# Modulation blocks of the second MLP summed on VectorE; positions loaded as rows

### What is the reference?

```python
c_act = jax.nn.silu(c)                                   # 1 x 1024
for i in range(DEPTH):                                   # DEPTH = 2
    mod = (c_act @ ada_w[i] + ada_b[i])[:, None, :]      # ada_w: 2 x 1024 x 6144
    sh1, sc1, g1, sh2, sc2, g2 = jnp.split(mod, 6, axis=-1)
    h = rms_norm(x, norm_mix_g[i]) * (1 + sc1) + sh1
    ...
    x = x + g1 * y
    h = rms_norm(x, norm_mlp_g[i]) * (1 + sc2) + sh2
    x = x + g2 * sq_relu_mlp(h, mlp_w1[i], mlp_w2[i])
```

### Which lines change?

Blocks 18 to 21 are accumulated on VectorE like most others, then summed by PE (`sum_mods`), read by ScalarE (`mod_rows`) and turned by PE (`turn_mods`). In the first MLP VectorE's steps 2 and 5 hold two modulation blocks, the others one, written out in place of a loop; blocks 20 and 21 go behind the fourth unit of blocks 2 to 5 of the block-sparse stage, one half each. Positions are loaded as two rows of 128 and turned into columns by PE.

```diff
-    ADA_PE = [[0, 2, 1, 3], [18, 19, 20, 21]]
+    ADA_PE = [0, 2, 1, 3]
+    ADA_STEP = {1: [12], 2: [13, 14], 3: [15], 4: [16], 5: [17, 18], 6: [19]}
...
+            nc.gpsimd.dma_start(pos_i[:, :], pos_d[0, :].rearrange("(b p) -> b p", p=P)).then_inc(pos_in, 16)
...
-            with nc.allow_non_contiguous_dma(reason="256 numbers"):
-                nc.gpsimd.dma_start(pos_i[:, :], pos_d[0, :].rearrange("(b p) -> p b", p=P)).then_inc(ang_in, 16)
...
-            for l, first, end in ((0, 5, 12), (1, 0, 7)):
+            for l, first, end in ((0, 5, 12), (1, 0, 12)):
                 with pool.Fori(first, end) as n:
                     for half in range(2):
                         pool.wait_ge(ada_mac, 8 * n + 8 * ada_turn(12 * l - 1) + 4 * (half + 1))
                         load(l, n, half)
...
# PE, first norm
                 pe.wait_ge(c_ok, 1)
+                pe.wait_ge(pos_ok, 1)
+                tr(ps[:, 4, KC:KC + TB], pos_f[:, :], eye[0:TB, 0:TB]).then_inc(pos_T, 1)
...
+                pe.wait_ge(pos_cp, 1)
                 ada_cols(0, 4)
...
# PE, block-sparse stage
-                for i in range(4):
-                    for half in range(2):
-                        sides[1 + i][1 + half] = lambda i=i, half=half: rows(i, half)
-                sides[5][1] = lambda: ada_cols(7, 1, 12)
+                sides[5][1] = lambda: sum_mods(3, 0)
+                sides[5][2] = lambda: turn_mods(3, 1)
...
# ScalarE, block-sparse stage
-                    tasks.setdefault((n + 2, 3), []).append(lambda n=n: ada_out(4 + n))
...
-                tasks[5, 3] = [lambda: read_v(0), lambda: ada_out(7)]
+                tasks[5, 3] = [lambda: read_v(0)]
+                tasks[6, 1] = [lambda: mod_rows(3, 0)]
...
# VectorE, block-sparse stage (the clearing of a bank, zero_rows, is dropped)
                     tasks[n + 2, 2] = [lambda n=n: scale(n)]
+                    tasks[n + 2, 3] = [lambda n=n: ada(20 + n // 2, n % 2)]
...
# VectorE, MLP
+                    for j in range(1, NJ - 1):
+                        places = [1, 3] if j == NJ - 2 else [5, 7] if len(ADA_STEP[j]) == 1 else [2, 4, 6, 7]
+                        halves = [(b, half) for b in ADA_STEP[j] for half in range(2)]
+                        step(8 * j + base + 8, j, more=j < NJ - 2, adas=dict(zip(places, halves)))
```

More of the change, by code:

```diff
@@ L114, in trunk_kernel @@
         dec = sb("dec", [P, GH, NCH])
-        pos_i = sb("pos_i", [P, TB], I32)
+        pos_i = sb("pos_i", [TB, P], I32)
         trig = sb("trig", [P, 2, TB * HD // 2])
@@ L175, in trunk_kernel @@
         inv_f = area(14 * K1 + 384, HD // 2)
+        pos_f = area(12 * K1, P)[0:TB]
         c_rows = area(2 * K1, P)[0:KC]
         ada_pre = [area((4 + 2 * i) * K1, KC // 2, COLS) for i in range(4)]
-        mod_row = area(13 * K1, COLS)
-        ada_row = [area(13 * K1, 2, COLS)[0:97], area(10 * K1, 2, COLS)[0:97]]
+        mod_row = area(10 * K1, COLS)
+        late_acc = area(10 * K1 + 512, 2, COLS)
+        ada_row = area(13 * K1, 2, COLS)[0:97]
         ps = ctx.enter_context(nc.psum_tensor("ps", [P, 8, COLS], F32))
@@ L196, in trunk_kernel @@
         x_in = [sem(f"x_in{i}") for i in range(TB)]
-        ang_in = sem("ang_in")
+        ang_in, pos_in, pos_ok, pos_T, pos_cp = (sem("ang_in"), sem("pos_in"), sem("pos_ok"), sem("pos_T"),
+                                                 sem("pos_cp"))
         tab_in, con_in = sem("tab_in"), sem("con_in")
@@ L244, in trunk_kernel @@
         N_VEC = 3 + 2 * DEPTH
-        ADA_FIRST = ADA_PE[0]
+        ADA_FIRST = ADA_PE
         SETS_SILU_SIN, SETS_LN_EXP = "silu_and_others", "natural_log_exp_and_others"
         def ada_turn(b):
-            return b - 8 if isinstance(b, int) and b > ADA_PE[1][-1] else b - 4
+            return b - 4
         N_PAIRS = [0, 4, 12, 20]
@@ L265, in acc_slot, with acc_of @@
             return (b + 4) % ADA_ACC
+        def acc_of(b):
+            return late_acc[:, b - 18] if b in (18, 19) else ada_acc[:, acc_slot(b)]
         def in_bank(n, tb):
@@ L347, in _ @@
                         load(l, n, half)
-            with pool.Fori(7, 11) as n:
-                for half in range(2):
[L350 to L354, removed]
         @block.sync
@@ L497, in sum_mods @@
                 for i in range(4):
-                    z = mm(ps[32 * i:32 * i + 32, bank, :], ones[:, 0:32], ada_acc[:, acc_slot(b0 + i)],
+                    z = mm(ps[32 * i:32 * i + 32, bank, :], ones[:, 0:32], acc_of(b0 + i),
                            start=True, stop=True)
@@ L529, in ada_cols @@
                 for q in range(4):
-                    z = mm(ps[:, bank, c0 + q:c0 + q + 1], ada_row[i // 4][:, i % 2, q * P:(q + 1) * P],
+                    z = mm(ps[:, bank, c0 + q:c0 + q + 1], ada_row[:, i % 2, q * P:(q + 1) * P],
                            sel[0:97, :], start=True, stop=True)
@@ L808, in gate1 @@
                         fin_gate(16 + i, 2 + i)
[L810 to L816, removed]
                 def turn_rot(n):
@@ L971, in ada_out @@
                     act.wait_ge(col_T, i - 1)
-                A(ada_row[i // 4][:, i % 2], ps[0:97, (6, 7, 0, 1, 0)[min(i, 4)], :], ACT.Copy).then_inc(row_ok, 1)
+                A(ada_row[:, i % 2], ps[0:97, (6, 7, 0, 1)[i], :], ACT.Copy).then_inc(row_ok, 1)
             def modulate_tile(v, tb, quarters):
@@ L1277, in ada @@
             def ada(b, half, acc=None):
-                acc = ada_acc[:, acc_slot(b)] if acc is None else acc
+                acc = acc_of(b) if acc is None else acc
                 t = ada_turn(b)
@@ L1307, in mods @@
                 l, s = v // 2, v % 2
[L1308 to L1313, removed]
+                dve.wait_ge(mod_T, v)
+                m = ps[:, bank, :].rearrange("p (q i r) -> p i q r", q=4, i=4)[:, :, :, 0]
                 at = C_AB + (4 * l + 2 * s) * KC
@@ L1376, in first_norm @@
                     scaled(0, tb)
+                    if tb == 0:
+                        dve.wait_ge(pos_in, 16)
+                        V.tensor_copy(pos_f[:, :], pos_i[:, :]).then_inc(pos_ok, 1)
                 angles()
@@ L1392, in first_norm @@
                     lo_at(u)
-            def zero_rows():
-                dve.wait_ge(a_ok, A_NORM[2] + 8)
-                V.memset(ps[:, 0, :], 0.0).then_inc(set_up, 1)
             def norm(v):
@@ L1663, in hidden, with step @@
                                         m_hi[:, 2 * b:2 * b + 2].bitcast(F32), ALU.subtract).then_inc(m_ok, 1)
-                def step(u0, j, first=False, more=True, ada_b=None, ada_slot=None):
-                    for c in range(4):
+                def step(u0, j, first=False, more=True, adas={}):
+                    for c in range(8 if more else 4):
                         lo(u0 + c, c)
@@ L1669, in step @@
                             hidden(j, u0 - 4, first)
[L1670 to L1676, removed]
+                        if c in adas:
+                            ada(*adas[c])
                 for u in range(4):
@@ L1682, in mlp @@
                 b = 12 * l + 11
[L1683 to L1688, removed]
+                step(base + 8, 0, first=True, adas={5: (b, 0), 7: (b, 1)})
+                if l == 0:
+                    for j in range(1, NJ - 1):
+                        places = [1, 3] if j == NJ - 2 else [5, 7] if len(ADA_STEP[j]) == 1 else [2, 4, 6, 7]
+                        halves = [(b, half) for b in ADA_STEP[j] for half in range(2)]
+                        step(8 * j + base + 8, j, more=j < NJ - 2, adas=dict(zip(places, halves)))
+                else:
+                    with dve.Fori(1, NJ - 2) as j:
+                        step(8 * j + base + 8, j)
+                    step(base + 8 * NJ - 8, NJ - 2, more=False)
                 for c in range(4):
@@ L1709, in angles @@
                 H2 = HD // 2
-                dve.wait_ge(ang_in, 32)
+                dve.wait_ge(ang_in, 16)
+                dve.wait_ge(pos_T, 1)
                 pos = stat[:, 188:190]
-                link(V.tensor_copy(pos, pos_i[:, :]))
+                V.tensor_copy(pos, ps[:, 4, KC:KC + TB]).then_inc(pos_cp, 1)
+                dve.wait_ge(pos_cp, 1)
                 for tb in range(TB):
@@ L1760, in _ @@
                     norm(2)
-                    zero_rows()
                     moba()
```

### What did one profiled run look like?

One profiled execution on the slowest core, in us unless ns is written; L12 is line 12 of the kernel. 1 busy time (PEld: TensorE's weight loads), 2 busy tenths in 40 slices (PEclk: granted clock), 3 DMA queues, 4 the chain that ended last, 5 costly groups with the idle time before them and its releaser, 6 DMA issues.

```text
span 677.8 us, 9677 instructions
## 1 busy us (share of the span) xinstructions
PE 637.7 (94%) x3554; PEld 523.0 (77%) x3554; DVE 470.1 (69%) x706; ACT 342.0 (50%) x584; POOL 42.0 (6%) x66
## 2 busy tenths in 40 slices
PE   4799999898999999999998999989989999999997
PEld 2457865676889998999776766667778998899885
DVE  3448999977787877787977756674768754555455
ACT  3346533547744444444568546474675434443450
POOL 3120001000000000000000001000000000000000
PEclk9599999999999999999999999999999999999999
DMA  8999688765598877887927857751448565556501
GB/s 273 355 388 389 223 307 290 262 208 178 175 319 306 294 262 254 303 314 252 343 90 238 310 197 248 249 187 48 139 128 319 184 196 189 183 189 199 193 19 63
DMA packets 59965, 156.98 MB, mean 232 GB/s; under 512 B 2804, under 2 KB 3296, under 8 KB 59936
## 3 DMA queue, kind: packets, MB, share of 16 engines
q1 hardware_dynamic: 48032, 112.41, 48.0%
q0 software_dynamic: 11904, 44.19, 19.1%
HBM read 155.54 MB, written 1.05 MB: 231 GB/s over the span
## 4 chain that ended last, share of the span: by engine, by line
PE 75%; DVE 11%; ACT 7%; issue 3%; DMA 2%; SPq 0%; ACTq 0%; DVEq 0%
PE ps L456 15%; PE ps L458 14%; PE ps L457 14%; PE ps L616 8%; PE ps L615 8%; PE ps L614 8%; DVE w_lo L1271 3%; PE ps L522 2%; DMA arena<-in_ada_w_dram 2%; DVE ada_acc L1289 2%; ACT arena L983 2%; ACT w_hi L920 2%; PE ps L530 1%; ACT arena L942 1%; PE ps L537 1%
## 5 line engine op out<-in xcount | busy, mean ns | idle before, releaser
L1271 DVE TENSOR_TENSOR w_lo<-w_raw,w_hi 128x1024 fp32r<-128x1024 f32 x192 | 232.0, 1221 | 140.2 <-ACT w_hi L920 140.0
L920 ACT ACTIVATE w_hi<-w_raw 128x1024 fp32r<-128x1024 f32 x192 | 200.9, 1057 | 216.6 <-PE ps L458 111.1
L456 PE MATMUL ps<-w_hi,a_hi 128*128 128x512 f32 x288 | 120.2, 417 | 18.7 <-DVE a_lo L1427 14.9
L614 PE MATMUL ps<-a_hi,w_hi 128*128 128x256 f32 x448 | 126.9, 283 | 0.0
L616 PE MATMUL ps<-a_hi,w_lo 128*128 128x256 f32 x448 | 126.8, 283 | 0.0
L615 PE MATMUL ps<-a_lo,w_hi 128*128 128x256 f32 x448 | 126.8, 283 | 0.0
L458 PE MATMUL ps<-w_hi,a_lo 128*128 128x512 f32 x288 | 114.2, 397 | 0.0
L457 PE MATMUL ps<-w_lo,a_hi 128*128 128x512 f32 x288 | 114.0, 396 | 0.0
L456 PE MATMUL ps<-w_hi,m_hi 128*128 128x512 f32 x256 | 100.3, 392 | 0.0
L457 PE MATMUL ps<-w_lo,m_hi 128*128 128x512 f32 x256 | 99.8, 390 | 0.0
L458 PE MATMUL ps<-w_hi,m_lo 128*128 128x512 f32 x256 | 99.7, 389 | 0.0
(11 more groups left out here) (181 smaller groups left out, 511.5 us busy)
## 6 DMA issues: line engine op xcount, KB each, us to landing
w_raw<-in_mlp_w_dram SPq DMA_DIRECT2D x64, 1024.0 KB, 5.5
ada_raw<-in_ada_w_dram POOLq DMA_DIRECT2D x40, 1024.0 KB, 6.6
w_raw<-in_gla_w_in_dram SPq DMA_DIRECT2D x12, 1024.0 KB, 15.5
w_raw<-in_moba_w_in_dram SPq DMA_DIRECT2D x12, 1024.0 KB, 8.1
ada_raw<-in_ada_w_dram SPq DMA_DIRECT2D x4, 1024.0 KB, 14.5
arena<-in_ada_w_dram SPq DMA_DIRECT2D x4, 1024.0 KB, 15.3
w_raw<-in_gla_w_out_dram SPq DMA_DIRECT2D x4, 1024.0 KB, 7.9
w_raw<-in_moba_w_out_dram SPq DMA_DIRECT2D x4, 1024.0 KB, 5.3
```

The costliest lines, as they stand in the source:

```text
L456: mm(out, hi, w_hi[:, slot, wc], start=first, stop=False)
L614: mm(o, w_hi[:, u, w], a_hi[:, a, :], start=u == 0 and k == 0, stop=False)
L920: A(w_hi[:, c % SPLIT], w_raw[:, c // 2, c % 2], ACT.Copy).then_inc(hi_made, 1)
L1271: V.tensor_tensor(w_lo[:, c % SPLIT], w_raw[:, c // 2, c % 2], w_hi[:, c % SPLIT].bitcast(F32), ALU.subtract).then_inc(lo_made, 1)
```

### How long did it take before?

| | |
|---|---|
| time, median of 3 (lowest to highest) | 679.52 us (678.77 to 680.21) |
| the profiled execution's own time | 679.52 us |
| span of the profiled execution | 677.8 us |
| PE busy | 637.7 us (94%) |
| VectorE (DVE) busy | 470.1 us (69%) |
| ScalarE (ACT) busy | 342.0 us (50%) |
| granted PE clock, mean | 0.984 |
| HBM read | 155.54 MB, 231 GB/s over the span |
| chain that ended last | PE 75%, DVE 11%, ACT 7%, issue 3%, DMA 2% |

### Did it help?

About level: a run takes 0.29% more time than it did.

| | before | after |
|---|---|---|
| time, median of 15 (lowest to highest) | 678.8 us (676.43 to 680.36) | 680.6 us (678.36 to 682.4) |
| ratio after to before, 95% interval | | 1.0029 (1.0016 to 1.0043) |
| span of the profiled execution | 677.8 us | 678.9 us |
| PE busy | 637.7 us | 628.5 us |
| VectorE (DVE) busy | 470.1 us | 491.3 us |

The account below looks back on a forecast made before the run. TensorE was taken to have the least slack in the block-sparse stage, fed by VectorE and ScalarE through four split buffers. 679.5 - 7 + 8 + 1.5 - 0.3 was put at about 681.5 us, range 676.5 to 685.5.

Parts of the forecast that it names:

- The gain of the blocks: Block-sparse stage, blocks 1 to 4: period falls from 15.9 to 14.4 us, together giving back about 7 us.
- The loss in the last block: Last projected block: PE's sum waits for VectorE's last half, made after its fourth subtraction; about 8 us lost.
- The first MLP: Two steps hold two modulation blocks; VectorE about 23.5 us, loads about 1.08 of the window, mostly hidden; 1.5 us charged.
- The positions: Kernel start: positions loaded as rows save perhaps 0.3 us, since other loads end last there.
- The way to a faster kernel: Block-sparse stage: VectorE runs ahead into the last block, blocks gain 2.9 us each, first MLP hides additions; about 674 us.

### Why was the prediction right, and which terms were mis-sized?

The prediction was 681.5 us, 2.0 more than the 679.5 it set out from (its terms as written add up to 681.7), and 680.6 us were measured, against 678.8 us before. It said that the block-sparse stage would give back in its last block what its earlier blocks had gained, and that the first MLP would lose a little. Both were so. The main cause of the outcome is the place of the last half of modulation, for which PE waited 7.2 us in the last block: with the same four halves one block earlier, and nothing else altered, that wait was gone and the kernel took 670.3 us, 0.9895 of the time before, where the change as made took 1.0029. That the number came so close is in part luck: the gain and the loss of the block-sparse stage were both put too low, and the two misses nearly cancel.

**The gain of the blocks, put at 7 us, was about 8.** The period of a block was put at 14.4 us and is 14.4 us (turns of rotated blocks at 391.29 and 405.71), against 15.9 us before. The reason given, that DVE's subtractions come later, fits: PE waited 1.7 and 1.4 us for them in these two blocks, against 0.6 us in a block of the kernel before. The first blocks gained more: at the first turn of a rotated block the stage was already 5.6 us ahead (20.8 us past the gate sums, from 370.48 to 391.29, against 26.4 before, from 370.91 to 397.31), and PE had waited for nothing until there. When PE stopped for the sum it was 56.9 us past the gate sums that open the stage (427.4, from 434.57 less the wait of 7.2, less 370.48); before, it reached that point about 65.2 us past them (the subtraction for the unit ended at 433.34, plus one unit of 2.75 us, less 370.91). The difference is 8.3 us.

**The loss in the last block, put at 8 us, was about 9, plus 0.9 behind it.** From the end of the second unit to the end of the fourth PE took 16.4 us (427.4 to 443.76) against 7.5 before (436.09 to 443.59). The step was: the sum waits for a half that DVE makes after its fourth subtraction, and PE's two remaining units wait behind the sum. The chain shows that order, and PE waited 7.2 us for the half. What the step left out is PE's clock. After a wait of 7.2 us the granted clock was 0.50, which is 1.2 GHz, so the sum took 1.93 us where 1.0 was reckoned, and the third unit with its cold start 4.0 us where 2.75 was. The turn behind it took 0.44 us where 0.9 was reckoned. Another fall to 0.50 came in the attention behind it and cost 0.9 us. Together the clock took 2.9 us, measured against the kernel with the halves earlier, whose clock stayed at 1.00 there. The Trainium skill, "TensorE: Matmul & The Clock Gate", section "HAM oscillation — how this bites in real kernels", describes this in a matmul kernel: its wait between bursts of matmuls throttles the engine, and the burst behind it starts cold. The trace agrees, with the sum at 1.93 against 1.00 us.

**The first MLP, charged 1.5 us, lost 1.7, by one late load.** The prediction reckoned with DVE's added work, 23.5 us in a step with two blocks, and with loads of 1.08 of the window, and held that the lead would hide most. In the stretches of 22.3 us that hold these two steps DVE was busy 20.3 and 20.2 us and the DMA share was 0.89 and 0.97, and a part of both fell into the stretch behind. The first double step cost PE nothing. In the second the last half, which can be loaded only when its buffer is free, landed 7.87 us after its issue, DVE stood 2.1 us for it, and PE waited 1.4 us for the split of the hidden part that stands behind it. The kernel with the halves earlier, which is the same here, shows the same wait of 1.3 us and an MLP of 153.8 us. With a quarter of the loads of the two added blocks, and all of DVE's operations, PE's wait was gone and the MLP took 152.2 us, as before the change. The Trainium skill, "DMA: Bandwidth & Descriptors", section "Issuing engines are not separate DMA queues", says that loads started by different engines run on the same 16 DMA engines and interleave. The trace agrees: from 293 to 320 us the modulation's loads took 7.8 us and the weights' 7.7 us at the median, where the weights' took 6.9 us before the change and 5.6 us with the quarter loads.

**The positions, put at 0.3 us, stay open.** With the positions as rows alone, and the modulation as before, the kernel measured 0.6 us less, with an interval from 1.6 less to 0.3 more. The traces before and after differ by 2.1 us ahead of the first MLP (183.63 against 181.52), and by 1.9 already at the first projection (29.28 against 27.35). All four profiles with rows start the first projection between 27.1 and 27.9. But the kernel before has one profile only, and three profiled kernels that are alike up to the first MLP (the changed one, the one with the halves earlier and the one with the quarter loads) reach it at 181.52, 180.07 and 180.59, so how much of the difference the change made is not shown.

The terms as measured, 8.3 gained, 8.9 and 0.9 lost in the block-sparse stage, 1.7 lost in the MLP and 0.6 gained at the start, give about 2.6 us more than before; the times give 2.0, with an interval from 1.1 to 2.9. The 0.6 is itself not shown.

The way to a faster kernel that the prediction named, VectorE running ahead into the last block, did not come about by itself: DVE had no lead there, as its last half ended 7.2 us after PE had stopped. With its order altered the kernel took 670.3 us, less than the 674 named for this way.

### What carries over to other kernels?

When work moves from a full engine to one with idle time, its average share says little: look at who consumes the last piece, and place that piece so that the consumer has other work of its own until it is there. Here one block of distance was worth about 9 us in the times and 10 us in the traces. Price a wait of PE with the lower clock behind it as well as with its own length. Where added loads go through a single pair of buffers, look at when the buffer comes free and how long a load takes in a full stretch, not at the mean share.

### What did the runs show of the hardware?

- A single wait of 7.2 us cost PE a further 2.9 us by the lower clock, a third of it in a stage behind. The window in which PE was busy 0.92 of 2 us (446 to 448) is the same before and after; only after did the clock fall behind it, to 0.50 in 450 to 452. Why it fell there is not shown: in the kernel that loaded only a quarter of the two added blocks, after a wait of 7.1 us, the clock stayed at 0.50 longer in the last block (until about 438) and did not fall in the attention. The cost was 2.9 us there as well.
- The kernel's start varies: the first MLP is reached anywhere from 180.0 to 183.6 us in six profiles of six kernels, and in one of them the clock was 1.00 from 20 to 24 us where it was 0.50 in the others. Three of these kernels are alike up to that point and still reach it 1.45 us apart (180.07 to 181.52); the latest showed a granted clock of 0.66 from 130 to 135 us, the other two 1.00.
